# Dilated attention heads: new order of a pair's steps on TensorE, 64x64 score tiles, minima of negated scores, output sums written in natural column order

## The edit

- `dil_scores` computes group 0 on 64x64 tiles as well: eight f32 matmul rows of 256 columns where there were four on 64x128.
- The scores are negated at their source (the scale of the queries, of the bias table and the mask change sign), the row minimum is taken instead of the maximum, and the exponential has a scale of -1. The negation and the drain ahead of it are gone, and `dil_max` counts four sums per pair. GpSimd waits for each sum singly.
- The order on TensorE is now: late scores, turnings 0 and 1, early scores, spread, values, turnings 2 and 3. VectorE takes the reciprocals first and the two late sums together.
- `dil_spread` and `dil_pv` write PSUM at every fourth column, so that the sums stand in natural token order; rounding and remainder read without a step.
- One half of the last values is read out by ScalarE.

```diff
@@ dil_scores @@
-                for j in range(2):
-                    r = slice(64 * j, 64 * j + 64)
-                    o = 0 if b else P
-                    pe.matmul(ps[:, 2 * b + j, o:o + S], q2T[r, 0, m, P * b:P * b + P], k2T[r, 0, m, :],
-                              start=True, stop=True)
-                for g in (1, 2):
+                for g in range(3):
                     for half in range(2):
                         s = slice(P * b + 64 * half, P * b + 64 * half + 64)
-                        o = P * key_chunk(b, 2) + 64 * ((g == 2) ^ half)
+                        o, n = (0 if b else P, S) if g == 0 else (P * key_chunk(b, 2) + 64 * ((g == 2) ^ half), 64)
                         for j in range(2):
                             r = slice(64 * j, 64 * j + 64)
-                            ins = pe.matmul(ps[64 * half:64 * half + 64, 2 * b + j, o:o + 64], q2T[r, g, m, s],
-                                            k2T[r, g, m, s], start=True, stop=True)
+                            ins = pe.matmul(ps[64 * half:64 * half + 64, 2 * b + j, o:o + n], q2T[r, g, m, s],
+                                            k2T[r, g, m, s if g else slice(0, S)], start=True, stop=True)
...
@@ dil_spread, dil_pv @@
-                        ins = pe.matmul(ps[r, 7 - 3 * (m % 2), S + t * P:S + (t + 1) * P], den[:, c:c + 1].broadcast_to([P, 64]), ident,
+                        to = streamed(ps[r, 7 - 3 * (m % 2), S:2 * S])[:, 2 * t:2 * t + 2, :]
+                        ins = pe.matmul(to, den[:, c:c + 1].broadcast_to([P, 64]), by_half,
...
-                            pe.matmul(ps[r, bank, P * b:P * b + P], v2[:, 0, kt, c], dil_e[m % 3][2 - 2 * b + j][:, o:o + P],
+                            pe.matmul(streamed(ps[r, bank, 0:S])[:, 2 * b:2 * b + 2, :], v2[:, 0, kt, c],
+                                      dil_e[m % 3][2 - 2 * b + j][:, o:o + P].rearrange("p (h i) -> p h i", h=2),
...
-                            ins = pe.matmul(ps[r, bank, q:q + 64], v_streams[:, 2 * b + half, c],
+                            ins = pe.matmul(ps[r, bank, 2 * b + half:S:4], v_streams[:, 2 * b + half, c],
...
@@ ScalarE: dil_exp, dil_high, last values @@
-                act.activation(e, e, ACT.Exp, bias=mx8[:, 4 * (m % 2) + c:4 * (m % 2) + c + 1],
+                act.activation(e, e, ACT.Exp, scale=-1.0, bias=mx8[:, 4 * (m % 2) + c:4 * (m % 2) + c + 1],
...
-                copy(act16[:, m, 0:S].rearrange("p (i c) -> p i c", c=4), dil_o[m % 2].rearrange("p (c i) -> p i c", c=4), A_POW)\
-                    .then_inc(sig("dil_hi"), 1)
+                copy(act16[:, m, 0:S], dil_o[m % 2], A_POW).then_inc(sig("dil_hi"), 1)
...
+            act.wait_ge(sig("w_used"), 2 * (DIL0 + 6) + 24)
+            copy(v_streams[64:P, 0:4:2, 512:D], ps[64:P, 5:7, :], 1.0 / SUM_POW).then_inc(sig("last_values"), 1)
...
@@ VectorE: dil_sum @@
-                dve.tensor_tensor_reduce(dil_e[m % 3][n], ps[:, 2 * t + j, 0:384], bm[h % 3][:, o:o + 384], 1.0, -3e38,
-                                         ALU.add, ALU.max, mx8[:, c:c + 1])
-                return c
-
-            def dil_negated(c, n):
-                dve.drain()
-                dve.tensor_scalar(mx8[:, c:c + n], mx8[:, c:c + n], -1.0, None, ALU.mult).then_inc(sig("dil_max"), 1)
...
+                dve.tensor_tensor_reduce(dil_e[m % 3][n], ps[:, 2 * t + j, 0:384], bm[h % 3][:, o:o + 384], 1.0, 3e38,
+                                         ALU.add, ALU.min, mx8[:, c:c + 1]).then_inc(sig("dil_max"), 1)
...
@@ GpSimd @@
-                    pool.wait_ge(sig("dil_max"), 3 * ((h - 3) // 2) + 3)
+                    pool.wait_ge(sig("dil_max"), 4 * ((h - 3) // 2) + 3 + (h - 3) % 2)
```

More of the change, by code:

```diff
@@ L262, in constants @@
                           (early >= 0) & (early <= 128)], 1)
-    relmask = np.where(rel, f(0), f(NEG)).astype(f)
+    relmask = np.where(rel, f(0), f(-NEG)).astype(f)
     inv = (f(1) / (f(10000.0) ** (np.arange(0, ROPE, 2).astype(f) / f(ROPE)))).astype(f)
@@ L1322, in dil_early @@
                 if m:
-                    pe.wait_ge(sig("dil_max"), 3 * m)
+                    pe.wait_ge(sig("dil_max"), 4 * m)
                 dil_scores(m, 0).then_inc(sig("dil_early"), 1)
@@ L1345, in dil_spread @@
                     pe.wait_ge(sig("dil_o"), m - 1)
+                by_half = ident.rearrange("p (h i) -> p h i", h=2)
                 for t in range(T):
@@ L2008, in qk_out @@
                     d, y = d.rearrange("p b (c i) -> p b c i", c=4), y.rearrange("p b (i c) -> p b c i", c=4)
-                copy(d, y, (1.0 if keys else 0.125) / SUM_POW).then_inc(sig("qkv_low"), 1)
+                copy(d, y, (1.0 if keys else -0.125 if n0 == DIL0 else 0.125) / SUM_POW).then_inc(sig("qkv_low"), 1)
             def qkv(n0, g, last, unsplit):
@@ L2742, in qk_out @@
             def qk_out(n0, s, g, keys, part, n):
-                d, y, scale = (q2T, k2T)[keys][:, g, 4 * part:4 * part + 4, :], banks(s)[0], (1.0 if keys else 0.125) / SUM_POW
+                d, y, scale = (q2T, k2T)[keys][:, g, 4 * part:4 * part + 4, :], banks(s)[0], 1.0 if keys else -0.125 if n0 == DIL0 else 0.125
+                scale /= SUM_POW
                 dve.wait_ge(sig("qkv_low"), n)
@@ L2792, in dil_sum, with dil_max_late @@
                 o = S * (1 - t)
-                dve.tensor_tensor_reduce(dil_e[m % 3][n], ps[:, 2 * t + j, 0:384], bm[h % 3][:, o:o + 384], 1.0, -3e38,
-                                         ALU.add, ALU.max, mx8[:, c:c + 1])
-                return c
-            def dil_negated(c, n):
-                dve.drain()
-                dve.tensor_scalar(mx8[:, c:c + n], mx8[:, c:c + n], -1.0, None, ALU.mult).then_inc(sig("dil_max"), 1)
-            def dil_max_late(m, j):
+                dve.tensor_tensor_reduce(dil_e[m % 3][n], ps[:, 2 * t + j, 0:384], bm[h % 3][:, o:o + 384], 1.0, 3e38,
+                                         ALU.add, ALU.min, mx8[:, c:c + 1]).then_inc(sig("dil_max"), 1)
+            def dil_max_late(m):
                 dve.wait_ge(sig("dil_late"), m + 1)
-                dil_negated(dil_sum(m, 1, j), 1)
+                for j in range(2):
+                    dil_sum(m, 1, j)
             def dil_max_early(m):
                 dve.wait_ge(sig("dil_early"), m + 1)
-                c = dil_sum(m, 0, 0)
-                dil_sum(m, 0, 1)
-                dil_negated(c, 2)
+                for j in range(2):
+                    dil_sum(m, 0, j)
             def dil_back(m, n):
@@ L2826, in dil_low @@
                 dve.wait_ge(sig("dil_hi"), m + 1)
-                natural = [v.rearrange("p (i c) -> p i c", c=4) for v in (act16[:, m, S:2 * S], act16[:, m, 0:S])]
-                dve.scalar_tensor_tensor(out=natural[0], in0=dil_o[m % 2].rearrange("p (c i) -> p i c", c=4), scalar=A_POW,
-                                         in1=natural[1], op0=ALU.mult, op1=ALU.subtract).then_inc(sig("dil_lo"), 1)
+                dve.scalar_tensor_tensor(out=act16[:, m, S:2 * S], in0=dil_o[m % 2], scalar=A_POW, in1=act16[:, m, 0:S],
+                                         op0=ALU.mult, op1=ALU.subtract).then_inc(sig("dil_lo"), 1)
             def last_values_out(s):
```

24 lines of the change are left out of this document (12 added, 12 removed).

## The computation

```python
DILATED_PAIRS = ((128, 1), (512, 4), (2048, 16))   # window, dilation; 16 heads of 64

def mixer_dilated(x, w_in, w_out, table):
    proj = x @ w_in
    ...
    for g, (window, dilation) in enumerate(DILATED_PAIRS):
        q, k, v = ...          # heads of group g
        o, lse = dilated_group(q, k, v, table, window, dilation)
        ...
    wts = jax.nn.softmax(jnp.stack(lses), axis=0)
    o = jnp.einsum('gbhs,gbhsd->bhsd', wts, jnp.stack(outs).astype(jnp.float32))
    return merge_heads(o.astype(x.dtype)) @ w_out
```

## Baseline

| | |
|---|---|
| time, median of 3 runs | 1267.04 us (1264.93 to 1267.05) |
| time of the profiled execution | 1267.19 us |
| its span | 1265.4 us |
| mean granted TensorE clock | 0.995 |
| busy: TensorE / VectorE / ScalarE / GpSimd | 97% / 66% / 49% / 8% |

### One profiled run, no edit

The page is one execution under the profiler, slowest core; times in us unless marked ns, Lnnn a source line. Parts: engine busy times, 40 slices in busy tenths (PEclk is TensorE's granted clock), DMA queues, the critical chain, the costliest instruction groups (busy, mean ns, idle before and its releaser), DMA issues.

```text
span 1265.4 us, 18007 instructions
## 1 busy us (share of the span) xinstructions
PE 1223.4 (97%) x7324; PEld 668.5 (53%) x7331; DVE 833.4 (66%) x1092; ACT 620.3 (49%) x691; POOL 97.1 (8%) x76
## 2 busy tenths in 40 slices
PE   6999999999999998999999899999999999999997
PEld 3577556446554444566665565443444564554343
DVE  5768767787876457756556756734577686853376
ACT  3557466435554348443444653443455464444361
POOL 1000000000000000600001410002000400000200
PEclk9999999999999999999999999999999999999999
DMA  8565544555665585565665001869974720468990
GB/s 288 171 233 168 165 132 136 199 191 200 200 214 199 201 233 199 191 206 201 200 200 189 13 2 69 330 233 383 409 304 168 241 90 34 152 250 316 409 400 35
DMA packets 102782, 258.09 MB, mean 204 GB/s; under 512 B 7905, under 2 KB 15228, under 8 KB 102700
## 3 DMA queue, kind: packets, MB, share of 16 engines
q1 hardware_dynamic: 102528, 256.86, 58.0%
q10 hardware_dynamic: 172, 0.08, 0.0%
HBM read 255.84 MB, written 1.08 MB: 203 GB/s over the span
## 4 chain that ended last, share of the span: by engine, by line
PE 79%; DVE 7%; issue 4%; ACT 3%; DMA 2%; DVEq 2%; POOL 1%; POOLq 1%; ACTq 0%; SPq 0%
PE ps L1183 10%; PE ps L1468 8%; PE ps L1233 7%; PE ps L832 5%; PE ps L1189 5%; PE ps L1448 4%; PE ps L1515 4%; PE ps L888 4%; PE ps L848 3%; PE ps L1144 3%; PE ps L915 3%; PE ps L838 3%; PE ps L1497 2%; PE ps L1577 2%; PE ps L894 2%
## 5 line engine op out<-in xcount | busy, mean ns | idle before, releaser
L2208 DVE SCALAR_TENSOR_TENSOR w_ring<-w_ring,w_hi 128x2048 f16<-128x2048 f32 (+3 forms) x155 | 346.9, 2250 | 112.0 <-ACT w_hi L1749 111.2
L1749 ACT ACTIVATE w_hi<-w_ring 128x2048 f16<-128x2048 f32 (+3 forms) x155 | 285.3, 1851 | 174.7 <-PE ps L1233 51.1
L1183 PE MATMUL ps<-actT,w_hi 128*128 128x512 f16 x608 | 137.5, 379 | 0.0
L1749 ACT ACTIVATE arena<-ps 128x256 f16<-128x256 f32 (+7 forms) x101 | 67.5, 681 | 125.6 <-PE ps L1189 71.8
L1183 PEld LDWEIGHTS ps<-actT,w_hi 128*128 128x128 f16 x608 | 59.3, 98 | 64.3 <-issue 0.4
L832 PE MATMUL ps<-w_hi,actT 128*128 128x512 f16 (+2 forms) x384 | 82.2, 367 | 0.0
L1189 PE MATMUL ps<-actT,w_ring 128*128 128x256 f16 x608 | 72.6, 273 | 0.0
L888 PE MATMUL ps<-w_hi,actT 128*128 128x512 f16 x288 | 68.1, 380 | 1.5 <-DVE actT L2239 1.5
L1189 PEld LDWEIGHTS ps<-actT,w_ring 128*128 128x128 f16 x608 | 59.4, 98 | 15.1
L2093 ACT ACTIVATE arena<-ps 128x256 f32<-128x256 f32 x32 | 12.2, 382 | 103.7 <-PE ps L1468 66.8
L716 POOL TENSOR_TENSOR stats<-stats 128x1 f32<-128x1 f32 x14 | 17.6, 1254 | 573.4 <-DVE stats L2277 295.7
(11 more groups left out here) (442 smaller groups left out, 2105.0 us busy)
## 6 DMA issues: line engine op xcount, KB each, us to landing
w_ring<-in_dil_w_in SPq DMA_DIRECT2D x36, 1024.0 KB, 5.2
w_ring<-in_w_ff SPq DMA_DIRECT2D x32, 1024.0 KB, 5.1
w_ring<-in_w_in SPq DMA_DIRECT2D x24, 1024.0 KB, 5.0
w_ring<-in_exp_w_gate SPq DMA_DIRECT2D x48, 512.0 KB, 8.5
w_ring<-in_exp_w_up SPq DMA_DIRECT2D x48, 512.0 KB, 9.8
w_ring<-in_exp_w_down SPq DMA_DIRECT2D x20, 1024.0 KB, 13.7
w_ring<-in_sb_w_in SPq DMA_DIRECT2D x12, 1024.0 KB, 6.0
arena<-in_exp_w_down SPq DMA_DIRECT2D x10, 1024.0 KB, 12.9
```

The source lines that it names most:

```text
L1183: pe.matmul(ps[:, bank + c, :], w_h[:, k, c * P:(c + 1) * P], aT[:, kk, :], start=(kk == 0), stop=False, skip_group_check=True)
L1749: return act.activation(dst, src, ACT.Copy, scale=scale)
L2208: dve.scalar_tensor_tensor(out=lo16(h)[:, 0:kn * c], in0=slot(h)[:, 0:kn * c], scalar=W_POW, in1=hi16(h)[:, 0:kn * c], op0=ALU.mult, op1=A ...
```

## On the chip

The kernel now needs 1.1% less time.

| | before | after |
|---|---|---|
| median of 4 runs each | 1267.05 us (1264.93 to 1270.2) | 1252.83 us (1252.69 to 1253.84) |
| ratio, 95% interval | | 0.9893 [0.987, 0.9916] |
| profiled execution, its span | 1267.19, 1265.4 us | 1252.89, 1250.8 us |
| stage, late scores of pair 1 to the first f16 matmul | 692.53 to 750.66, 58.13 us | 692.89 to 737.41, 44.52 us |

The changed kernel is faster by 14.3 us in the profiled executions (14.2 by the medians); 12.6 were forecast. The stage gives 13.6 of them, where the forecast's 46 us in place of 58 was 12.

The account below looks back on a forecast made before the run. A loop over three engines, not TensorE's work, was taken to bound the dilated heads. Tiles 2.7, paired turnings 1.2, waits 6.3 and clock 2.4 sum to 12.6 us, so 1267.2 becomes 1254.6 us; range 1251.5 to 1262.

Parts of the forecast that it names:

- The loop as the bound, TensorE late next: Dilated heads: a loop over three engines sets the step, 6.6 to 7.0 us; afterwards TensorE's 5.24 us of work does.
- so there is still room, at 5.24 as well: GpSimd's masks: a pair takes 3.2 to 3.4 us of a step, so waiting for each minimum singly costs nothing.
- Neither is on the path of an ordinary step any more, so the sum is the same at both ends: Rounding and remainder on ScalarE and VectorE: reading without a step shortens them but leaves the forecast time unchanged.
- All waits that stay: TensorE's waits left in the stage: 5.0 us, counted as 4.3 since waits hide shape changes; 6.3 us of waits go.
- Clock, 2.4 us: TensorE's slow stretch in the stage: it followed a 2.72 us wait; with 1.7 left the clock holds, saving 2.4 us.
- Sums at every fourth column, 0: Spread and values writing PSUM with a step of 4: f32 runs at about half the f16 rate, so no cost.
- (b): Rival: strided PSUM writes make spread and values take 1.2 to 1.6 times as long; 1257 to 1262 us; chance 0.07.
- (c): Rival: strided PSUM writes run at half pace, costing 13.4 us; 1268 us, no change; chance 0.07.
- (d): Rival: strided PSUM writes run at a third of the pace or less; slower, 1283 us; chance 0.05.
- (a): Rival: the clock falls again at the remaining 1.7 us wait, losing 2.4 us; 1257.0 us; chance 0.12.
- (e): Rival: copies behind turnings three and four come late, TensorE waits 0.6 to 0.7 us each step; 1260 us; chance 0.05.
- Shifts as a whole: Everything behind the stage keeps its order and moves earlier by the full gain, 12.6 us.

Follow-up runs that it names:

- run 1: The changed kernel with spread and values written to PSUM in plain columns again, rounding and remainder reading with a step: 1255.03 us, 0.9903.
- run 12: The changed kernel itself, unedited, timed again beside two further edited kernels: 1253.18 us, 0.9884.
- run 5: The kernel before with only the new order on TensorE and VectorE, nothing else of the change: 1264.8 us, 0.998.
- runs 9, 4 and 6: The changed kernel with, for 9, pair 2's remainder formed four times: 1255.82 us; for 4, TensorE's old order: 1260.63 us; for 6, maxima, drains and negations again: 1260.19 us.
- run 2: The changed kernel with 40 bf16 matmuls of zeros added ahead of the loop, at column steps 1, 2 and 4: 128 columns take 0.056, 0.109 and 0.109 us.
- Run 11: The changed kernel with the weight split moved behind the loop, two idle turns for six, and early turnings ahead of the previous pair's values at the end: 1250.73 us, 0.9863.

## Looking back

### Why the prediction was right, and where it was not

- **The loop as the bound, TensorE late next: shown.** The step is TensorE's work, 5.18 us for 5.24 forecast. Neither the order alone (stage 53.7) nor the changed kernel with the old order (50.0) or with the negations (50.9) gets there; it takes order and minima together. What the prediction missed here is GpSimd: "so there is still room, at 5.24 as well" looked at GpSimd's time, not at VectorE's beside it. The 0.91 of the earlier trace rows reads as 0.6 of remainder (its length in later steps of the same trace, GpSimd being idle) and 0.3 of waiting for GpSimd's sum, which ended at 707.49, 0.39 ahead of it; with minima that sum stands at another place, and the remainder takes 0.43 to 0.56 in all steps but one (0.89 at 721.72).
- **64x64 tiles, 0.17 a set, 2.7 us:** 0.20, so 3.2 for 16 sets. **Pairs of turnings, 1.2:** 0.80 a pair, as forecast.
- **"Neither is on the path of an ordinary step any more, so the sum is the same at both ends": this step failed**, by 1.3 us in the stage (run 1). It holds for an ordinary step, but the rounding and the remainder are on the path at the split and at the end, where TensorE waits; at the start the wait is 0.28 with plain columns and without. With plain columns the split's wait is 1.70, which is the 1.6 to 1.7 forecast; without a step it is 1.33. All waits that stay are 3.0 us for 4.3 forecast. By place the forecast had 0.5 at the start, 1.6 to 1.7 at the split, 0.6 behind it and 2.2 at the end, 5.0 less 0.7 for hidden changes of shape; run 1 has 0.28, 1.70, 0.21 and 1.96, the changed kernel 0.28, 1.33, 0.20 and 1.17. Run 1 meets the split; start and the stretch behind the split were forecast 0.6 too dear, about what the 0.7 took off again, so that its 4.15 in all comes near 4.3 is in part luck.
- **Clock, 2.4 us: the sum held, the reason did not.** There is no slow stretch in the stage in either traced execution of the changed kernel (the one above and run 12), but the prediction had it depend on the length of one wait. The clock fell with a wait of 2.72, and while TensorE still stood, not after it (0.54 from 724.50 to 725.34); it fell behind 2.03 (run 5), and not behind 2.83, 2.38 and 2.18 (runs 9, 4 and 6). Each of these is one execution, and executions can differ where the work is the same: from 5 to 15 us of the span the granted clock was 0.76 and 0.68 in the two of the changed kernel, and 1.00 in run 9, whose edit comes some 700 us later. So what decides is not settled, and that 2.4 came out as forecast is in part luck.
- **Sums at every fourth column, 0: shown** by run 1. The paces of run 2 agree with the reason given: f32 takes 128 columns in 0.109 us, the pace that bf16 has with a step. Rivals (b), (c) and (d) fall with it; no slow clock in the stage and no wait ahead of a turning in an ordinary step rule out (a) and (e).
- **Last values, 0: agrees.** ScalarE and VectorE read their halves side by side from 693.00 (1.02 and 1.22 us), so the values are there at 694.22, under idle turns that end at 695.02 as before. Run 11's shorter idle turns made use of it.
- **"Shifts as a whole": off by 1.35 us between the two profiled executions.** From the end of the stage to the end of the span it is 514.74 us before (1265.4 - 750.66) and 513.39 after. TensorE's waits behind the stage, of the kernel before; in the changed one these rows are absent from the view:

```profile
PE ps L1468 <- DVE arena L2208: 0.5, 2, 0.3
PE ps L1515 <- issue: 0.4, 1, 0.4
PE ps L1557 <- DVE arena L2970: 0.3, 1, 0.3
```

  They are 1.2 us. But over the traces of all runs this distance goes from 513.1 to 515.4 us in no order of the stage's length (513.1 with a stage of 46.4, 514.8 with 53.7, 515.4 with 41.3), and run 12, the changed kernel again, has 513.9. So 1.35 is of the size by which executions differ: the step is neither borne out nor refuted to better than that, and that the difference fell on the gain's side is luck. That the weights' arrival decides is argued, not shown. The start was 0.36 later in the changed kernel, so 13.6 - 0.36 + 1.35 = 14.6 us of span.
- **The range:** its lower end, 1251.5, isn't what its two reasons give: 1254.6 less 2 for the waits and less 2.1 for the fastest run (1264.93 for 1267.04) is 1250.5. The result lies above both.

### What to carry to other kernels

Where three engines pass pieces in a ring, price the ring and not the busiest engine: the old order alone kept it above TensorE's work, and so did three negations of 0.15 us with their drains, and a GpSimd sum beside VectorE's remainder made a step with negations longer by 0.63 (6.26 for 5.63). Whether a step in PSUM costs anything is read from the pace of the matmul itself: f32 was already at the pace that a step allows. A stage is compared by the stage, and a kernel by several executions: what follows this stage took 513.1 to 515.4 us from trace to trace, a spread as large as single parts of the change.

### What was not expected of the hardware

- A step of 4 in PSUM costs bf16 matmuls no more than a step of 2: 0.109 us for 128 columns, plain 0.056.
- The same VectorE instruction took 0.43 us alone and 1.05 beside a GpSimd sum of 1.18, ending 0.28 after it.
- The granted clock fell with waits of TensorE of 2.03 and 2.72 us and held with 2.18, 2.38 and 2.83, in the same part of the program, each in one execution.
